# Second layer norm of the down stage shared with ScalarE, and three changes of loads, order and banks

## The edit

There are four parts.

1. Down stage: the norm of x2 is no longer done by VectorE's tensor_scalar (L2240). VectorE makes a bias of one column, ScalarE applies scale and bias to the whole tile, and VectorE multiplies by the weight after the embedding's sum of tile i-2.
2. Down stage, banks: the last two tiles' embedding matmuls take other banks.
3. Attention: split and norm of the finished quarters stand further apart in the order.
4. Loads: wk is loaded in chunk 15, and the first block of GLA's x in chunk 12, in buffer 3 (the buffers' numbers shift by 3).

```diff
@@ attention_order
             if s == 1 and ck.n in (14, 15):
+                yield "split", CHUNKS[ck.n - 2], 0
+            if s == 4 and ck.n in (14, 15):
                 yield "norm", CHUNKS[ck.n - 2], 0
             if s == 12 and ck.n == 15:
                 yield "split", before, 0
-            if s == 13 and ck.n == 15:
+            if s == 14 and ck.n == 15:
                 yield "norm", before, 0
-            if s == 0 and ck.n in (14, 15):
-                yield "split", CHUNKS[ck.n - 2], 0
@@ pool_att
+                    if s == 0 and ck.n == 15:
+                        pool.wait_ge(FULL, last_step(CHUNKS[14]))
+                        q.dma_start(out=wk[:].rearrange("p k n -> p (k n)"), in_=wk_d).then_inc(*gwk_in.tick("k", 16))
...
                             q.dma_start(out=wv.rearrange("p k n -> p (k n)"), in_=wv_d).then_inc(*gwv_in.tick(0, 16))
+                            q.dma_start(out=xT[:, 3], in_=xg_d[11].rearrange("p (k t) -> p k t", k=8)).then_inc(*xg_in[3].tick(0, 16))
...
-            for c in range(2):
-                q.dma_start(out=xT[:, c], in_=xg_d[11 - c].rearrange("p (k t) -> p k t", k=8)).then_inc(*xg_in[c].tick(c, 16))
-
             q.dma_start(out=um[:].rearrange("p a t -> p (a t)"), in_=um_d).then_inc(*gwk_in.tick("um", 16))
-            q.dma_start(out=usegb[:], in_=useg_d).then_inc(*gwk_in.tick("useg", 16))
-            q.dma_start(out=wk[:].rearrange("p k n -> p (k n)"), in_=wk_d).then_inc(*gwk_in.tick(0, 16))
+            q.dma_start(out=usegb[:], in_=useg_d).then_inc(*gwk_in.tick(0, 16))
+            for c in (1, 2):
+                q.dma_start(out=xT[:, c - 1], in_=xg_d[11 - c].rearrange("p (k t) -> p k t", k=8)).then_inc(*xg_in[c - 1].tick(c, 16))
@@ pe_down, embed
+                rp, rg = {NDT - 2: ((0, 1), (6, 7)), NDT - 1: ((4, 5), (2,))}[i] if i >= NDT - 2 else ((4, 5), (6, 7))
...
-                    ps = PS.take(pe, ("pp", i, h), (4, 5, 6, 7))
+                    ps = PS.take(pe, ("pp", i, h), rp)
...
-                    ps = PS.take(pe, ("pg", i, h), (4, 5, 6, 7))
+                    ps = PS.take(pe, ("pg", i, h), rg if len(rg) == 2 else ((2,), (6,))[h])
@@ act_down
-            deviation(act, "x2", 0, 128, st2[:, 0, :])
+
+            def normal(i):
+                deviation(act, "x2", i, 128, st2[:, 0, :])
+                act.wait_ge(zn_ok, ("x2", i))
+                a.activation(x1b(i), x1b(i), AF.Identity, scale=st2[:, 0, 14:15], bias=st2[:, 0, 15:16]).then_inc(*ln_x.tick(i))
+
+            normal(0)
...
                 if t < NDT:
-                    deviation(act, "x2", t, 128, st2[:, 0, :])
+                    normal(t)
@@ dve_down
                 if i < NDT:
-                    normal("x2", i, stx, lnpv[0])
+                    dve.wait_ge(mv_ok, ("x2", i)); dve.wait_ge(rs_ok, ("x2", i))
+                    v.scalar_tensor_tensor(stx[:, 15:16], stx[:, 12:13], -1.0, stx[:, 14:15], op0=ALU.mult, op1=ALU.mult).then_inc(*zn_ok.tick(("x2", i)))
                 if 2 <= i < NDT + 2:
                     embedded(i - 2)
+                if i < NDT:
+                    x = x1b(i)
+                    dve.wait_ge(ln_x, i)
+                    v.tensor_tensor(x, x, lnpv[0], op=ALU.mult).then_inc(*ln_b.tick(("x2", i)))
```

More of the change, by code:

```diff
@@ L337, in build_program @@
                 Sst = T(st, "Sst", (128, NH, DV))
-                wlr = T(st, "wlr", (128, 8, 2, 32), BF16); wk = T(st, "wk", (128, 8, 512), BF16)
+                wk = T(st, "wk", (128, 8, 512), BF16); wlr = T(st, "wlr", (128, 8, 2, 32), BF16)
                 wgkf = T(st, "wgkf", (128, 512)); um = T(st, "um", (128, 5, 128), BF16); useg = T(st, "useg", (128, 17)); usegb = T(st, "usegb", (128, 17), BF16)
@@ L397, in build_program @@
         kout = [sig(f"kout{i}") for i in range(4)]; vout = [sig(f"vout{i}") for i in range(4)]
-        pm_ok = sig("pm_ok"); rden_ok = sig("rden_ok"); lden_ok = sig("lden_ok"); dhi_ok = sig("dhi_ok"); dh_ok = sig("dh_ok")
+        pm_ok = sig("pm_ok"); rden_ok = sig("rden_ok"); lden_ok = sig("lden_ok"); dh_ok = sig("dh_ok")
         def columns(ck, s):
@@ L623, in first_linear @@
             def first_linear():
-                pe.wait_ge(xg_in[0], 0); pe.wait_ge(gwl_in, "lr")
+                pe.wait_ge(xg_in[3], 0); pe.wait_ge(gwl_in, "lr")
                 ps = PS.take(pe, ("lr", 0), (6,))
@@ L628, in first_linear @@
                     for g in range(4):
-                        ins = t_.matmul(ps[g * 32:(g + 1) * 32, 0:512], wlr[:, k + 4 * (g % 2), g // 2, :], xT[:, 0, k + 4 * (g % 2), :], start=k == 0, stop=k == 3)
+                        ins = t_.matmul(ps[g * 32:(g + 1) * 32, 0:512], wlr[:, k + 4 * (g % 2), g // 2, :], xT[:, 3, k + 4 * (g % 2), :], start=k == 0, stop=k == 3)
                 ins.then_inc(*PS.full(("lr", 0)))
@@ L634, in first_linear @@
                     for k in range(8):
-                        ins = t_.matmul(ps[:, 0:512], xT[:, 0, k, 0:128], wv[:, k, h * 512:(h + 1) * 512], start=k == 0, stop=k == 7)
+                        ins = t_.matmul(ps[:, 0:512], xT[:, 3, k, 0:128], wv[:, k, h * 512:(h + 1) * 512], start=k == 0, stop=k == 7)
                     ins.then_inc(*PS.full(("v", 0, h)))
@@ L882, in dve_att @@
                     last_c = c
-                    v.tensor_copy(dh[:, 0, 0:hi - lo], den[:, lo:hi]).then_inc(*dhi_ok.tick(c))
-                    dve.wait_ge(dhi_ok, c)
+                    v.tensor_copy(dh[:, 0, 0:hi - lo], den[:, lo:hi]).then_inc(*sphi_ok.tick(("den", c)))
+                    dve.wait_ge(sphi_ok, ("den", c))
                     v.tensor_tensor(dh[:, 1, 0:hi - lo], den[:, lo:hi], dh[:, 0, 0:hi - lo], op=ALU.subtract).then_inc(*dh_ok.tick(c))
@@ L945, in build_program @@
         ring = lambda i: PR if i == "s" or i <= F0 else PRO
-        xbuf = lambda c: c % 4
+        xbuf = lambda c: (c + 3) % 4
         par = lambda i: 1 if i == "s" else i % 2
@@ L1012, in pool_gla @@
             q.dma_start(out=flat(wq[:]), in_=wq_d).then_inc(*gwq_in.tick(0, 16))
-            x_load(2)
             q.dma_start(out=flat(cau[:]), in_=cau_d).then_inc(*gmask_in.tick("cau", 16))
@@ L1634, in xcols @@
         def xcols(k, c):
-            return xB[:, k, 0:130] if c == 4 else xT[:, c, k, :]
+            return xB[:, k, 0:130] if c == 4 else xT[:, xbuf(c), k, :]
         def over_gla(e):
@@ L1748, in x1_cols @@
             t = lo // 128
-            return xT[:, t // 4, :, (t % 4) * 128:(t % 4 + 1) * 128]
+            return xT[:, xbuf(t // 4), :, (t % 4) * 128:(t % 4 + 1) * 128]
         def sp_out(sp):
@@ L2064, in build_program @@
         wdB_in = sig("wdB_in"); wdD_in = sig("wdD_in"); wpp_in = sig("wpp_in"); wpg_in = sig("wpg_in"); lnp2_in = sig("lnp2_in"); lnp3_in = sig("lnp3_in"); x1_in = [sig(f"x1_in{i}") for i in range(4)]
-        x2b_ok = sig("x2b_ok"); res_ok = sig("res_ok"); y_out = [sig(f"y_out{i}") for i in range(4)]
+        x2b_ok = sig("x2b_ok"); ln_x = sig("ln_x"); res_ok = sig("res_ok"); y_out = [sig(f"y_out{i}") for i in range(4)]
         NDT = 17
@@ L2200, in columns_of @@
                 a.copy(x2T[:, i % 2], PS[key].bitcast(BF16).rearrange("p (k t) -> p k t", k=8)).then_inc(*PS.done(key))
-            deviation(act, "x2", 0, 128, st2[:, 0, :])
+            def normal(i):
[3 more added lines that the diff above has]
+            normal(0)
             half_width(0)
-            deviation(act, "x2", 1, 128, st2[:, 0, :])
+            normal(1)
             columns_of(0)
@@ L2252, in sums @@
                 if i >= 1:
-                    dve.wait_ge(ln_a, ("x2", i - 1))
+                    dve.wait_ge(ln_x, i - 1)
                 statistics("x2", i, x, stx)
```

## The computation

```python
def trunk_layer(...):
    ...                                   # GLA branch, dilated attention branch
    m = jax.nn.sigmoid(gate_a) * ya + jax.nn.sigmoid(gate_b) * yb
    x = layer_norm(ALPHA * x + m @ w_out, ln1_g, ln1_b)
    f, conv_new = conv_ffn(x, conv_prev, w_up, conv_w, conv_b, w_down)
    x = layer_norm(ALPHA * x + f, ln2_g, ln2_b)
    x = layer_norm(ALPHA * x + jax.nn.sigmoid(x @ w_ple_gate) * (pe @ w_ple_proj), ln3_g, ln3_b)
```

## Baseline

| what | us |
|---|---|
| three timed runs: 2136.8, 2139.2, 2416.33; median | 2139.2 |
| profiled execution's own time | 2133.46 |
| its span, slowest core | 2132.4 |
| span: busy PE / VectorE / ScalarE / GpSimd | 1964.6 / 1271.7 / 940.8 / 422.0 |
| 1940 to 2090 us: busy PE / VectorE / ScalarE / GpSimd | 150.00 / 143.13 / 66.28 / 59.06 |
| start of the embedding's products (L2261) | 1939.57 and, ten tiles on, 2084.33 |
| start of the projection's matmuls (L2168) | 1999.99 and, five tiles on, 2071.29 |
| PE's wait before L2168 of tile 15, for VectorE | 9.08 |
| VectorE: mean of one L2261 / L2250 / L2232 / L2233 / L2235 | 0.676 / 0.684 / 0.695 / 0.676 / 0.209 |
| ScalarE: mean of one L2217 (sigmoid) / L1860 / L1862 (deviation) | 0.595 / 0.203 / 0.203 |
| first linear matmuls of GLA (L629) start | 540.60 |

### Its profile

How to read it: one execution, slowest core, us unless ns; L and a number is a source line. 1 busy time by engine, 2 the same in 40 slices (tenths; PEclk the granted TensorE clock), 3 DMA queues, 4 the chain that set the end, 5 groups by cost and what they waited for, 6 DMA issues and landing times.

```text
span 2132.4 us, 45600 instructions; the slowest of 8 cores (2115.1 to 2132.4 us)
## 1 busy us (share of the span) xinstructions
PE 1964.6 (92%) x16555; PEld 1083.3 (51%) x16555; DVE 1271.7 (60%) x2213; ACT 940.8 (44%) x1764; POOL 422.0 (20%) x509
## 2 busy tenths in 40 slices
PE   4988999887799999999998999999799999999994
PEld 3655666665345555556665444444344444444441
DVE  1445566566545555557665433338666666579997
ACT  1334233333344444456666322217655555434443
POOL 3434444433100000000000000004300000024333
PEclk9999999998799999999999999999999999999997
DMA  9675562612788789877572532105643221342221
GB/s 152 113 151 119 108 138 54 125 39 35 140 146 179 155 175 184 167 144 140 103 134 50 124 65 36 35 15 173 190 81 71 38 40 31 61 108 81 67 85 62
DMA packets 76109, 219.35 MB, mean 103 GB/s; under 512 B 8818, under 2 KB 38514, under 8 KB 67188
## 3 DMA queue, kind: packets, MB, share of 16 engines
q0 software_dynamic: 40080, 137.09, 38.4%
q1 hardware_dynamic: 35812, 79.35, 11.4%
HBM read 313.79 MB, written 39.70 MB: 166 GB/s over the span
## 4 chain that ended last, share of the span: by engine, by line
PE 64%; DVE 11%; issue 10%; DMA 9%; ACT 3%; POOL 2%; DVEq 0%; SPq 0%; ACTq 0%; POOLq 0%
PE ps L1065 14%; PE ps L1967 14%; PE ps L1683 10%; PE ps L584 6%; PE ps L591 5%; DMA sb_kvKB<-kb 3%; PE ps L1664 2%; DMA scr_x<-sb_xr 2%; DMA sb_aw<-wdil 1%; ACT sb_P L768 1%; PE ps L1084 1%; PE ps L613 1%; PE ps L2136 1%; DVE sb_r L2240 1%; DMA sb_xa<-xa 1%
## 5 line engine op out<-in xcount | busy, mean ns | idle before, releaser
L1967 PE MATMUL ps<-sb_xT,sb_r 128*128 128x512 bf16 x1280 | 279.5, 379 | 0.0
L584 PE MATMUL ps<-sb_xa,sb_aw 128*128 128x256 bf16 (+1 forms) x1952 | 222.2, 272 | 28.3 <-DMA sb_xa<-xa 25.6
L1065 PE MATMUL ps<-sb_r,sb_xT 128*128 128x512 bf16 x992 | 228.5, 381 | 4.9 <-DVE sb_khat L1515 4.9
L584 PEld LDWEIGHTS ps<-sb_xa,sb_aw 128*128 128x128 bf16 x1952 | 182.2, 99 | 61.6 <-issue 33.3
L1967 PEld LDWEIGHTS ps<-sb_xT,sb_r 128*128 128x128 bf16 x1280 | 124.4, 98 | 146.3
L1065 PEld LDWEIGHTS ps<-sb_r,sb_xT 128*128 128x128 bf16 x992 | 95.9, 98 | 119.3 <-issue 12.0
L591 PE MATMUL ps<-sb_aw,sb_xa 128*128 128x512 bf16 x552 | 132.6, 385 | 16.7 <-DVE sb_rtmp L819 10.0
L818 DVE TENSOR_TENSOR sb_rtmp<-ps,sb_tab 128x512 f32<-128x512 f32 (+1 forms) x122 | 81.3, 666 | 102.9 <-PE ps L584 98.9
L1486 DVE CAST sb_vb<-ps 128x512 bf16<-128x512 f32 x64 | 44.3, 692 | 141.7 <-PE ps L1065 141.7
L2049 DVE SCALAR_TENSOR_TENSOR sb_cacc<-sb_attnT,sb_cw,sb_cacc 128x512 f32<-128x512 f32 x88 | 66.1, 751 | 105.0 <-ACT sb_cacc L2018 105.0
L824 DVE TENSOR_TENSOR sb_P<-sb_P,sb_mask 128x1024 bf16<-128x1024 bf16 x96 | 66.0, 688 | 101.3 <-ACT sb_P L768 101.3
(11 more groups left out here) (311 smaller groups left out, 3823.4 us busy)
## 6 DMA issues: line engine op xcount, KB each, us to landing
sb_xT<-xg POOLq DMA_DIRECT2D x16, 1024.0 KB, 17.4
sb_kvKA<-ka POOLq DMA_DIRECT2D x16, 1024.0 KB, 10.7
sb_kvVA<-va POOLq DMA_DIRECT2D x16, 1024.0 KB, 17.0
sb_xa<-xa POOLq DMA_DIRECT2D x10, 1024.0 KB, 11.9
sb_kvKB<-kb POOLq DMA_DIRECT2D x16, 640.0 KB, 20.1
sb_kvVB<-vb POOLq DMA_DIRECT2D x16, 640.0 KB, 24.3
sb_r<-wu POOLq DMA_DIRECT2D x20, 512.0 KB, 5.3
sb_xr<-xr SPq DMA_DIRECT2D x17, 512.0 KB, 4.8
```

The source lines that it names most:

```text
L584: ins = t_.matmul(ps[:, a * 256:a * 256 + n], w[0][:, k, (2 * qd + a) * 128:(2 * qd + a + 1) * 128], src(k), start=k == 0, stop=k == 7)
L1065: ins = t_.matmul(ps[:, 0:512], x_of(i, k), w(k), start=k == 0, stop=k == 7)
L1967: ins = t_.matmul(ps[:, 0:n], w[:, f % 2, k, col:col + 128], xcols(k, c)[:, 0:n], start=k == 0, stop=k == 7)
```

## Forecast, written ahead of the run

The prediction took a loop of waits over VectorE, GpSimd and ScalarE to bound the down stage at 16.4 us a tile; -11 us in attention and +29 us there made +18, so 2157 us, range 2126 to 2174.

## On the chip

The edit cost 1.2% of the run time.

The kernel after took 2164.67 us in the median of five timed runs, the kernel before 2139.2 us. The ratio is 1.0124, 95% interval 1.0107 to 1.014: 25.5 us slower. Runs in which one die ran at a lower clock are left out of this and all other ratios, though not out of the medians.

What follows compares the result with a forecast made beforehand.

Steps and rivals of the forecast that it cites:

- Attention's gain: In attention, moving split and norm apart removes TensorE's waits for the split denominator and the slower matmuls after: 11 us off.
- The loop's length: In the down stage, a closed chain of waits over VectorE, GpSimd and ScalarE takes 16.4 us a tile, against 14.48.
- The stage's loss: Down stage slower by 1.95 us a tile, 27 us on 14 tiles, and some 2 us where it starts: +29.
- The loads: Early loads change little: the first linear matmuls follow at 540.60 us with no transfer ending a wait there.
- The new banks: In the down stage TensorE's 9.1 us wait before tile 15 goes, but returns nothing because VectorE's chain sets the end.
- The other side, 2120 us: If y's deviation does not hold VectorE in the down stage, TensorE's rate rules, the stage loses nothing: 2120 us.
- 8 us for the tail: In the 2120 us case, the down stage's tail gains some 8 us.

## Review

### Why the prediction was right

The forecast was 2157 us, because a loop closes over three engines, and the kernel took 2164.7 us with that loop. The mechanism and the loop's length were right. Attention's gain was mis-sized, and the down stage's loss came out because errors in its parts cancelled.

**The main cause.** The change makes the kernel slower because it closes a loop over VectorE, GpSimd and ScalarE in the down stage, 16.42 us a tile, where a tile took 14.48 us before in the same stretch. The down stage alone grew from 277.9 to 307.3 us. With the down stage's part alone the kernel took 2171.2 us (ratio 1.0144), with everything but that part 2133.3 us (0.9971). With y's deviation put ahead of x2's half-width copy on ScalarE, one exchange that takes no work away, it took 2127.0 us (0.9948), and 2124.5 us (0.9931) with the weight multiply put ahead of the embedding's sum. Both open the loop and leave the pass on ScalarE. So it is not the pass or its table load by itself that costs, but what stands behind what.

**The loop's length, predicted at 16.4 us.** Measured 16.42. It could be summed from the profile before, since every piece but one was in it. That one, the pass on ScalarE, was put at 1.13 us with its hand-over and is 1.26. The Trainium skill, page "ScalarE: Activation LUTs", section "What ACT_TABLE_LOAD costs", gives 186 ns and 0.833 ns an element, and 93 ns more for each operand of scale or bias that is a column; for 1,024 elements with both that works out, as an estimate, at 1.23 us. The trace agrees: 1.24 us.

**The stage's loss, predicted at 29 us (27 in 14 tiles, 2 at its start).** Measured 29.4 us, but the close agreement is luck. By the starts of VectorE's 17 embedding products (medians of the cores), the way from the stage's first matmul to the first of them grew from 36.7 to 40.2 us, 3.5 us for the predicted 2. The 14 distances behind it grew from 207.6 to 229.9 us, 22.3 us for the predicted 27: the loop's 16.42 us came as forecast, but the tiles before took 14.83 us on average, not the 14.48 of the stretch from which the sum took its rate, since some early ones are longer. The last two distances grew from 18.9 to 22.4 us, 3.5 us that no term had. Why these two grew was not taken apart.

**Attention's gain, predicted at 11 us.** This step was missed in size. The mechanism was right: the three waits for the split denominator, 9.09 us, went. From the first scores to the first gate matmul of GLA the two kernels with the old order took 503.8 and 506.4 us, and the six with the new order 497.6 to 500.9 us, a gain of 3 to 9 us and some 6 us on average. The term took the waits and the slow matmuls behind them off in full, as if TensorE's next work was ready. It was not: on the slowest core TensorE waits, with the order alone, 0.70 and 1.96 us for rotary products, and its waits for a bank between the norm's halves grew from 1.28 to 3.44 us. These 4.82 us of new waits, all for VectorE, are about what is missing.

**The loads, predicted to change little.** Order and loads together made the kernel some 6 us faster, no more than the order can give. GLA's stretch was 606.5 us before and 610.3 after, 607.4 with the down stage's part alone, 608.3 with the order alone and 607.1 with order and loads. On three cores of the kernel after TensorE waited 4.4 to 5.7 us for the caches' keys, on the others at most 0.4, and on none before for more than 1.4. But such waits stand without the moved loads too, up to 5.9 us with the order alone and 4.7 with the down stage's part alone, so they are not proof against the loads. The differences of the stretch have the size of the spread between executions: whether the loads cost GLA a microsecond or two stays open.

**The new banks, predicted to take TensorE's 9.1 us wait before tile 15 away and to return nothing.** They return nothing: the down stage took 307.0 us with the old banks, in the kernel with its part alone, and 307.3 us with the new ones, and with the loop opened 273.0 and 273.4 us. But the wait did not go. With the old banks and the loop TensorE waited 7.56 us there on the slowest core for VectorE's products, and in the kernel after 6.65 us for ScalarE's copy of the turned x2.

**The sum.** -11 and +29 gave 2157 us. With the some 6 us that attention gave and the stage's 29.4 it would have been 2162 to 2163; measured were 2164.7.

**The other side, 2120 us.** It was given for a deviation that doesn't hold VectorE. That is what the two kernels with the loop opened are, and they took 2127.0 and 2124.5 us. TensorE's rate rules there: from the first to the last matmul for w_down it took 230.7 us before, and 230.7 and 230.6 us in these two. Both of the forecast's terms were too large: 8 us for the tail, which from the last matmul for w_down to the end fell from 47.6 to 42.3 and 42.2 us, and 11 us for attention.

### What to carry to other kernels

When an operation moves to another engine or to another place in an engine's order, write down for each engine what stands ahead of what, and follow the waits round: a chain that comes back to its start one tile later sets the time per tile, however idle every engine is. Its length can be summed from start-to-start distances of the profile before the change is made, and only what is new in it has to be estimated. A longer stage in which no engine is full any more (here TensorE fell from 150.00 to 134.27 us of 150 and VectorE from 143.13 to 91.59) is a sign of such a loop, and an exchange of two instructions on the engine that waits last may open it.

A wait that is taken away gives back only the time by which the next thing needed is ready earlier. Where one late engine feeds all of them, look up the next wait before counting the first in full: here some 6 of 11 us came.

When a forecast sum comes out, compare its parts too. Here 29 us against 29.4 hid 22.3 us where 27 had been expected, and 3.5 us in two tiles of which nothing had been said.

### What the runs showed of the hardware that had not been expected

VectorE's embedding sums (two of 128x512, both inputs in SBUF) took 1.28 us with GpSimd idle and 2.53 us beside a GpSimd add; its multiply of 128x1024 took 1.20, 2.08 or 3.19 us, by how much of it met an add. The kernel with the deviation ahead is free of these collisions in its sums and multiply and had VectorE busy for 106.09 of 150 us, the one with the multiply ahead for 127.02 us; their down stages are 273.4 and 273.1 us. An engine a fifth more busy cost no time where TensorE is the limit.

In the looped stage the granted clock of TensorE fell in one tile. In the kernel after it had waited 1.84 us until 2034.47 us, and the granted clock was 0.72 of full speed on average from 2034 to 2040 us, with weight loads 0.43 us apart in place of 0.21: the lower level, 1.2 GHz against 2.4 GHz, for a part of that stretch. From 2050 to 2056 us, in the next tile, it was 1.00. The wait alone does not tell when the clock falls: seven other tiles of 1940 to 2090 us have one of 1.77 to 1.92 us, and the clock of the whole stretch was 0.99. The lower clock didn't lengthen the loop, since no matmul is among its rows. The windows view of these stretches, PE alone:

```profile
2034.00:2040.00 6.00, 5.31 (x17) 0.72 0.40 148
...
2050.00:2056.00 6.00, 5.85 (x27) 1.00 0.45 175
```
